# The second block of a two-block network: what its engines wait for, and when its rows and weights are loaded

### What does this kernel compute?

```python
for i in range(DEPTH):                                   # DEPTH = 2
    h = rms_norm_2(x, norm_g[i])
    proj = h @ w_in[i]                                   # 1024 x 4096
    rq, rk, rv, rz, mq, mk, mv, mz = jnp.split(proj, cuts, axis=-1)     # 512 columns each
    r_out = retention(rotary(heads(rq, RET_HEADS), pos), rotary(heads(rk, RET_HEADS), pos),
                      heads(rv, RET_HEADS), ret_norm_g[i])              # 4 heads, centred and normed per head, times the gain
    r_out = jax.nn.silu(rz.astype(f32)) * r_out
    q_m = rms_norm_2(heads(mq, MOBA_HEADS), q_norm_g[i])
    k_m = rms_norm_2(heads(mk, MOBA_HEADS), k_norm_g[i])
    m_out = moba(q_m, k_m, heads(mv, MOBA_HEADS), rel_bias)             # 4 heads; 256 rows are one block: causal attention
    m_out = jax.nn.silu(mz.astype(f32)) * m_out
    y = jnp.concatenate([r_out, m_out], axis=-1).astype(x.dtype) @ w_out[i]
    x = x + y
    gate = jax.nn.sigmoid((rms_norm_2(x) @ w_ple_gate[i]).astype(f32))
    e = rms_norm_2(p[i] @ w_ple[i], ple_norm_g[i]).astype(f32)          # p[i]: 256 x 256
    x = x + (gate * e).astype(x.dtype)
```

### What does the change do?

The barriers inside the second block and between its layers are replaced by waits on the operations whose data is needed. The first two chunks of `w_in_2` of each layer are asked for as soon as their buffers are free, which is before `peer10` ends for layer 0. The gain rows, the transposed `p` and the embedding weights of both layers are loaded at the block's start. GpSimd's copies before the heads are gone: TensorE turns the inputs from `big` directly. The embedding product stands directly behind the heads, in PSUM banks of its own, and its norm is made before the residual. The retention norm is made for each pair of heads; its gain is multiplied into the silu gate beforehand. The gate's product is used in pieces of 512 columns. The diff, with longer removed parts left out (they stand in the functions above):

```diff
--- before.py
+++ after.py
...
-        self.pT = self.big[:, 3, 256:768].rearrange("p (k n) -> p k n", k=2)
+        self.pT = [self.big[:, 3, 256 + 512 * i:768 + 512 * i].rearrange("p (k n) -> p k n", k=2) for i in range(2)]
+        self.ple_w = [[self.bb[:, 2048 * i + 1024 * c:2048 * i + 1024 * (c + 1)].rearrange("p (k n) -> p k n", k=2) for c in range(2)]
+                      for i in range(2)]
...
+    def in2_sp(self, sp, i, chunks):
+        for c in chunks:
+            self.load_w(sp, c % 2, [(self.wk(c % 2), self.columns("w_in_2", i, self.in2_cols(c).start // BANK))], (f"in2{i}", "mm", c, 1), f"in2{i}", c)
     def second_sp(self, sp, i):
...
+        d, g = self.d, self.small[:, 128:384]
+        self.in2_sp(sp, i, range(2))
+        if i == 0:
+            self.after(sp, "peer10")
+            for n in range(2):
+                self.load_row(sp, n, d["norm_g_2"][n:n + 1, :], f"norm2nd{n}", 0)
+        else:
+            sp.wait_ge(self.dve, "qk ready", 0)
...
-        self.load_row(sp, 4, d["ret_norm_g_2"][i:i + 1, :], "ret gain", i)
-        self.load_row(sp, 3, d["ple_norm_g_2"][i:i + 1, :], "ple gain", i)
         if i == 0:
...
+            self.tables_in.inc(sp.e.dma_start(self.rot2, d["rot2"]))
+            self.tables_in.inc(sp.e.dma_start(self.decay, d["decay"]), "tables 2")
+            for n in range(2):
+                self.load_row(sp, 4 + n, d["ret_norm_g_2"][n:n + 1, :], "ret gain", n)
+                self.load_row(sp, 3 - n, d["ple_norm_g_2"][n:n + 1, :], "ple gain", n)
+                self.p_in.inc(sp.e.dma_start(self.pT[n], d["pT"][n].rearrange("(k p) n -> p k n", p=P)))
+                for c in range(2):
+                    ins = sp.e.dma_start(self.ple_w[n][c], self.columns("w_ple_2", n, c))
+                    if n and c:
+                        self.p_in.inc(ins, "p")
+                    else:
+                        self.p_in.inc(ins)
+        self.in2_sp(sp, i, range(2, 8))
+        sp.wait_ge(self.pe, "heads", i, 1, "pv", 1)
         self.residual_sp(sp, f"out2{i}", "w_out_2", i, 1)
         self.linear_sp(sp, f"gate2{i}", 2, lambda c: self.columns("w_ple_gate_2", i, c), last=1)
-        self.linear_sp(sp, f"ple2{i}", 2, lambda c: self.columns("w_ple_2", i, c), kc=2, last=1)
...
         if i:
-            self.after(pe, "second0")
+            pe.wait_ge(self.act, "gate20", "out", 1, 1)
         pe.wait_ge(self.dve, f"norm2nd{i}", "normed")
...
         self.linear_pe(pe, f"in2{i}", self.lhs, [0, 1], 8, self.act)
-        self.end(pe, f"in2{i}")
-        self.after(pe, f"in2{i}")
+        pe.wait_ge(self.dve, "qk ready", i)
+        pe.wait_ge(self.act, f"in2{i}", "out", 7, 1)
         self.heads2_pe(pe, i)
-        self.end(pe, f"heads{i}")
-        self.after(pe, f"heads{i}")
+        self.ple_pe(pe, i)
+        pe.wait_ge(self.act, "ple out", i, 1, 1)
         pe.wait_ge(self.dve, "mixed 2", i)
...
+    def ple_bank(self, c, t):
+        return 4 * c + 2 + t
+    def ple_pe(self, pe, i):
+        pe.wait_ge(self.p_in, "p")
+        for c in range(2):
+            for t in range(2):
+                for k in range(2):
+                    ins = pe.e.matmul(self.ps[:, self.ple_bank(c, t), :], self.pT[i][:, k, t * P:(t + 1) * P], self.ple_w[i][c][:, k, :],
+                                      start=k == 0, stop=k == 1)
+                pe.inc(ins, "ple", i, c, t)
     def second_act(self, act, i):
         if i:
-            self.after(act, "second0")
+            act.wait_ge(self.dve, "second h", 0)
         self.norm_act(act, f"norm2nd{i}", [0, 1])
...
                 act.inc(act.e.copy(self.big[:, t, self.in2_cols(c)], self.ps[:, (c % 2) * 2 + t, :]), f"in2{i}", "out", c, t)
+        act.wait_ge(self.dve, "qk ready", i)
         for t in range(2):
...
+            act.inc(act.x.activation(self.silu2(t), self.z2(t), ACT.Tanh, scale=0.5), "silu tanh", i, t)
         self.heads2_act(act, i)
-        self.end(act, f"heads{i}")
-        self.after(act, f"heads{i}")
+        for c in range(2):
+            for t in range(2):
+                act.wait_ge(self.pe, "ple", i, c, t)
+                act.inc(act.e.copy(self.merged[:, 2 + t, c * BANK:(c + 1) * BANK], self.ps[:, self.ple_bank(c, t), :]), "ple out", i, c, t)
+        self.transposed_act(act, f"m2T{i}", 2, self.xT)
+        junk = self.tmp[:, 0:2, :].rearrange("p a b -> p (a b)")
         for t in range(2):
-            act.wait_ge(self.dve, "centred", i, t)
-            act.inc(act.e.activation(self.tmp[:, t, :], self.merged[:, t, 0:BANK], ACT.Square), "centred squares", i, t)
-        self.transposed_act(act, f"m2T{i}", 2, self.xT)
+            act.inc(act.x.activation(junk, self.merged[:, 2 + t, :], ACT.Square, accum_out=self.small[:, 10 + t:11 + t]))
+        act.mark("ple squares", i)
...
+    def silu2(self, t):
+        return self.tmp[:, 2 - 2 * t:4 - 2 * t, :]
...
     def second_dve(self, dve, i):
-        if i:
-            self.after(dve, "second0")
-        else:
+        if not i:
             self.after(dve, "peer10")
         mixed = lambda t: self.merged[:, t, :]
-        self.norm_dve(dve, f"norm2nd{i}", [0, 1], mixed, (0, 1, 2), False)
+        self.norm_dve(dve, f"norm2nd{i}", [0, 1], mixed, (i, None, None), False)
...
         dve.wait_ge(self.gain_in, "qk gain 2", i)
...
+        dve.mark("qk ready", i)
+        dve.wait_ge(self.row_in[4 + i], "row", "ret gain", i)
         for t in range(2):
-            dve.mark("silu free", i, t)
-            sg = self.tmp[:, 2:4, :]
+            sg, z = self.silu2(t), self.z2(t)
             dve.wait_ge(self.act, "silu tanh", i, t)
             dve.inc(dve.x.tensor_scalar(sg, sg, 0.5, 0.5, ALU.mult, ALU.add))
-            dve.inc(dve.x.tensor_tensor(self.z2(t), self.z2(t), sg, ALU.mult))
-        self.end(dve, f"in2{i}")
-        self.after(dve, f"in2{i}")
+            dve.inc(dve.x.tensor_tensor(z, z, sg, ALU.mult))
+            dve.inc(dve.x.tensor_tensor(z[:, 0, :], z[:, 0, :], self.bc[:, 4 + i, 0:BANK], ALU.mult))
         self.heads2_dve(dve, i)
...
+        dve.mark("mixed 2", i)
+        e, s = self.merged[:, 2:4, :], self.small[:, 10:12]
+        dve.wait_ge(self.row_in[3 - i], "row", "ple gain", i)
+        dve.wait_ge(self.act, "ple squares", i)
+        dve.inc(dve.x.tensor_scalar(s, s, 1.0 / D, EPS, ALU.mult, ALU.add), "ple norm", i, "mean")
+        dve.wait_ge(self.pool, "ple norm", i, "rstd")
         for t in range(2):
...
+            dve.inc(dve.x.scalar_tensor_tensor(out=e[:, t, :], in0=e[:, t, :], scalar=self.small[:, 10 + t:11 + t], in1=self.bc[:, 3 - i, :],
+                                               op0=ALU.mult, op1=ALU.mult))
         self.residual_dve(dve, f"out2{i}", [0, 1], None)
         dve.wait_ge(self.pe, f"m2T{i}", "turn", 3)
         self.norm_dve(dve, f"norm ple{i}", [0, 1], mixed, None, False)
...
+        for c in range(2):
+            cols = slice(c * BANK, (c + 1) * BANK)
+            for t in range(2):
+                gate, hh = self.big[:, t, cols], self.h[:, t, cols]
+                dve.wait_ge(self.act, f"gate2{i}", "out", c, t)
+                dve.inc(dve.x.tensor_scalar(gate, gate, 0.5, 0.5, ALU.mult, ALU.add))
+                dve.inc(dve.x.tensor_tensor(gate, gate, e[:, t, cols], ALU.mult))
+                dve.inc(dve.x.tensor_tensor(hh, hh, gate, ALU.add))
+        dve.mark("second h", i)
         self.end(dve, f"second{i}")
...
-                st = self.w[s][:, 0:1024].rearrange("p (a d) -> p a d", a=8)
-                pe.wait_ge(self.pool, *key, "staged", s, 3)
                 if pair:
...
                     for j in range(4):
-                        ins = pe.e.transpose(self.ps[:, 4 * s + b, j * P:(j + 1) * P], st[:, 4 * b + j, :], self.ident[:, :])
+                        first = 2 * D * b + BANK * (j // 2) + pair * 256 + s * P
+                        ins = pe.e.transpose(self.ps[:, 4 * s + b, j * P:(j + 1) * P], self.big[:, j % 2, first:first + P], self.ident[:, :])
                     pe.inc(ins, *key, "turn", s, b)
             for s in range(2):
                 T = self.w[s][:, 1024:2048].rearrange("p (b n) -> p b n", b=2)
...
                 for b in range(2):
                     act.wait_ge(self.pe, *key, "turn", s, b)
                     act.inc(act.e.copy(T[:, b, :], self.ps[:, 4 * s + b, :]), *key, "turned", s, b)
+            if pair:
+                self.ret_squares_act(act, i, 0)
             for s in range(2):
                 sm3 = self.w[s][:, 2560:3072].rearrange("p (q k) -> p q k", q=2)
                 mx = self.small[:, 400 + 8 * s:408 + 8 * s]
...
                     first = half * BANK + pair * 256 + s * P
                     act.inc(act.e.copy(self.merged[:, 0:2, first:first + P],
                                        self.ps[:, B + 1, half * 256:(half + 1) * 256].rearrange("p (n d) -> p n d", n=2)), *key, "o", s, half)
+        self.ret_squares_act(act, i, 1)
+    def ret_squares_act(self, act, i, pair):
+        act.wait_ge(self.dve, "heads", i, pair, "centred")
```

(59 more changed lines are left out.)

### What does the profiler show before the change?

How to read it: one execution, slowest core, us unless ns; L and a number is a source line. 1 busy time by engine, 2 the same in 40 slices (tenths; PEclk the granted TensorE clock), 3 DMA queues, 4 the chain that set the end, 5 groups by cost and what they waited for, 6 DMA issues and landing times.

```text
span 4230.2 us, 28473 instructions
## 1 busy us (share of the span) xinstructions
PE 3274.3 (77%) x10226; PEld 1382.4 (33%) x10226; DVE 1961.6 (46%) x4413; ACT 378.6 (9%) x923; POOL 1546.2 (37%) x1607
## 2 busy tenths in 40 slices
PE   8989879777888887678877779786466656696786
PEld 3463344422442325322222213445111111144343
DVE  0051043767666644656665422345666665212132
ACT  1000041011000001000000010131000000002121
POOL 0010000455655652566666600003566666400000
PEclk9989989877999998889989889998778878797998
DMA  4134314887999997899999964216799999832312
GB/s 181 61 119 181 154 70 169 331 306 287 408 406 404 403 379 263 339 402 411 403 408 412 380 257 159 91 60 262 301 363 369 366 360 373 318 122 80 123 66 96
DMA packets 257129, 1125.38 MB, mean 266 GB/s; under 512 B 29552, under 2 KB 34672, under 8 KB 237788
## 3 DMA queue, kind: packets, MB, share of 16 engines
q0 software_dynamic: 221184, 805.40, 49.4%
q1 hardware_dynamic: 32380, 312.82, 19.1%
q10 hardware_dynamic: 3424, 5.34, 0.3%
HBM read 1117.06 MB, written 6.40 MB: 266 GB/s over the span
## 4 chain that ended last, share of the span: by engine, by line
PE 44%; DVE 21%; DMA 12%; issue 8%; POOL 7%; another core or an unknown queue 5%; ACT 2%; SPq 1%; DVEq 0%; ACTq 0%; POOLq 0%
PE ps L228 15%; DVE big L1994 9%; POOL big L2025 7%; DMA big<-in_u,xT 5%; PE ps L1854 5%; PE ps L587 4%; PE ps L1793 4%; DMA big<-in_v,xT 4%; PE ps L342 4%; DMA w<-in_w_in 2%; PE ps L599 1%; PE ps L527 1%; PE ps L749 1%; PE ps L1412 1%
## 5 line engine op out<-in xcount | busy, mean ns | idle before, releaser
L1854 PE MATMUL ps<-big,bc 128*32 128x512 f32 x3072 | 1056.0, 698 | 338.4 <-DMA big<-in_v,xT 216.5
L1994 DVE CUSTOM_DVE_ANT_0 big<-big,ps 128x1024 f32<-128x1024 f32 x768 | 920.9, 1213 | 249.6 <-DMA big<-in_u,xT 226.5
L2025 POOL DMA_INDIRECT big<-in_u,xT x768 | 731.3, 952 | 629.5 <-issue 205.7
L2025 POOL DMA_INDIRECT big<-in_v,xT x768 | 732.3, 953 | 406.2 <-issue 200.6
L228 PE MATMUL ps<-w,xT 128*128 128x512 f32 x1408 | 612.8, 597 | 19.7 <-DMA w<-in_w_in 13.1
L1854 PEld LDWEIGHTS ps<-big,bc 128*32 128x32 f32 x3072 | 192.8, 119 | 1079.1 <-issue 555.8
L228 PEld LDWEIGHTS ps<-w,xT 128*128 128x128 f32 x1408 | 268.7, 192 | 359.0 <-issue 346.9
L342 PE MATMUL ps<-w,small 128*2 128x512 f32 x384 | 184.4, 637 | 41.3 <-DMA w<-in_w_mod 40.6
L467 POOL TENSOR_TENSOR small<-small 128x32 f32<-128x32 f32 (+1 forms) x8 | 33.2, 4156 | 486.1 <-DVE small L438 334.8
L1793 PE MATMUL ps<-tmp,w 128*128 128x256 f32 x768 | 179.7, 395 | 14.7 <-issue 12.4
L587 PE MATMUL ps<-w,xT 128*128 128x512 f32 x384 | 172.9, 610 | 17.0 <-DMA w<-in_w_in 15.3
(11 more groups left out here) (296 smaller groups left out, 3121.3 us busy)
## 6 DMA issues: line engine op xcount, KB each, us to landing
w<-in_w_in SPq DMA_DIRECT2D x58, 2048.0 KB
w<-in_w_mod SPq DMA_DIRECT2D x24, 2048.0 KB
w<-in_w_conv SPq DMA_DIRECT2D x24, 1536.0 KB
w<-in_peer_wq SPq DMA_DIRECT2D x12, 2048.0 KB
w<-in_w_out SPq DMA_DIRECT2D x10, 2048.0 KB
w<-in_conv_out_w SPq DMA_DIRECT2D x6, 2048.0 KB
big<-in_u,xT POOLq DMA_INDIRECT x768
big<-in_v,xT POOLq DMA_INDIRECT x768
```

Source lines behind the costliest of these rows:

```text
L1854: ins = pe.e.matmul(self.ps[32 * g:32 * g + 32, 2 + half, :], p["diag"][part % 2][:, 256 * g + 32 * m:256 * g + 32 * m + 32], p["ring"][:, ...
L1994: dve.inc(dve.e.tensor_tensor_reduce(out=row, in0=row, in1=p["xc"], scale=1.0, scalar=0.0, op0=ALU.mult, op1=ALU.add, accum_out=p["hid"][t ...
L2025: ins = pool.e.indirect_dma_start(p["ring"][:, slot, :], None, table, bass.IndirectOffsetOnAxis(index, 0))
```

### How long did it take before?

| | before |
|---|---|
| median of the timed runs | 4240.99 us |
| time of the profiled execution, and its span | 4231.58 us, 4230.2 us |
| mean granted TensorE clock | 0.882 |
| TensorE / VectorE / ScalarE / GpSimd busy | 77% / 46% / 9% / 37% of the span |
| first block's last expert stage ends | at about 3679 us of the span |
| second block, first layer / second layer | about 278 us / 273 us |

### Did it help?

The kernel now needs 1.7% less time.

The changed kernel takes 4159.22 us (median of 9 runs, 4148.95 to 4180.04) where the kernel before takes 4231.23 us (median of 10 runs). The ratio is 0.9827 with a 95% interval of 0.9803 to 0.9851: 72 us less. The prediction said 4179 us, 4164 to 4194; the time lies 5 us under that range.

A forecast was written before the change was run, and what follows sets the result against it. TensorE's projections set the second block's time, with idle gaps between them. Savings of 31.5 us per layer, together 63, less 1 for the loads ahead, from 4241 gave 4179 us, range 4164 to 4194.

The forecast's parts named there:

- the term for the stretch behind the heads: Last head to `w_out_2`: 18 us hold 3.7 us of matmul; embedding product 9 or 10 us there; saving 5 and 4.
- Tails: At each layer's end, 21 us shrink to one tanh and three short VectorE operations, 3 us: saving 18 per layer.
- From `w_in_2` to the first scores: Before the heads, the 8 us without a matmul go, gating running beside the turning: saving 7.5 us per layer.
- Within the heads: VectorE centres the first pair and waits for its squares behind the second pair's copies: costing 2 us per layer.
- Into the layers: Layer starts: first, weight load of 12.64 us moved earlier, saving 3; second, 12.9 us shrink to about 9, saving 4.
- The danger named: Expert stage: early load disturbs the gather stream, stretching some 680 us by a tenth, giving 4247 us; chance of slower 0.01.
- The 1 us charged for it: Start of the expert stage: loading 4 MB early, with DMA 52% busy over 40 us, costs about 1 us.

### Why was the prediction right in most of its mechanisms and too small in its sum?

The measured outcome, 72 us less, has one main cause: the embedding product and its norm no longer stand alone at the end of each layer but behind the heads, where TensorE would have stood idle for VectorE's norm. The tail after the gate's product fell from 20.5 to 2.5 us in both layers, 36 us of the 70 that the traces show. That this part carries half the gain was measured from both sides: with the embedding product, its norm and its sum put back alone, the changed kernel's second block was 39 us longer (4190.8 us, ratio 0.9928 to the kernel before, against 0.9827 for the change), and with them moved alone, barriers kept, the kernel before was 33 us faster (4204.2 against 4237.0 us). The rest comes chiefly from waits on data in place of barriers, in front of the heads and behind them: with the barriers put back alone the second block took 32 us more (4185.6 us, ratio 0.9905).

The prediction added up what each stretch between the large products would lose. Its step that failed is the term for the stretch behind the heads: it priced the embedding product at the lower clock and saved 9 us there, where the traces show 16.7. Point by point, predicted against the two traces, both layers together:

- Tails: 36 predicted, 36 measured. The step was right to the tenth, and so was its reason: what is left is one tanh and three short VectorE operations.
- From `w_in_2` to the first scores: 15 predicted, 14.3 measured (7.9 and 6.4). With all barriers put back the stretch was 13.1 and 13.5 us in place of 7.4, so the barrier was the cause of 5.7 and 6.1 of them; VectorE's gates are now made while TensorE turns the inputs. The remaining 2.2 and 0.3 us go with GpSimd's copies, which took 1.44 us in front of the turning, and the clock; no run tried the copies alone.
- Within the heads: a loss of 4 predicted, 1.4 measured (28.1 and 27.5 us for 27.1). Most of the first pair's centring and squares hides beside the second pair's copies; with the norm made for all heads at once behind them, the heads were 1.5 and 0.4 us shorter.
- Behind the heads: 9 predicted, 16.7 measured (18.7 to 10.35 us in each layer). This is the term that was mis-sized. I put the embedding product at 9 or 10 us at the lower clock, and let its copy and 3.7 us of turning follow. That the product sets the length, and not the norm beside it, was right: the norm ends 0.6 us before the product's last copy. But the product took 6.88 us, at a granted clock of 1.00. It follows the last pair's products without a gap: in the first layer the clock had been 0.55 in the 4.3 us before, in which TensorE was busy throughout, and in the second it was at 1.00 for 2.0 us already. The turning, with the clock up, took 2.8 us with its copies in place of 4.3. Where barriers put 7 idle us in front of the product, it took 9.25 and 9.79 us: the figure I had put in belongs to a kernel that still waits there.
- `w_out_2` in the first layer: not in the sum, 2.3 us saved, since it began at full clock (27.75 us for 30.02). The gate's product in the second layer lost 2.1 us by beginning at the low one, 0.50 in its first 4 us. Such losses move from product to product between kernels; the 2.3 and the 2.1 are luck, one each way.
- Into the layers: 3 and 4 predicted, 1.9 and 2.9 measured. The reason given for the first, the weight load of 12.64 us that the chain ended with, was wrong: beside it bias, norm and turns ended only 0.4 us earlier, and 1.5 of the 1.9 us are the bias product at a higher clock (5.20 to 3.69 us). Loaded late again, the weights were on nobody's path, and the start was 1.7 us longer by the bias product alone. Into the second layer, two things ended later before: the weights, asked for behind five small loads, and the norm's gain row, for which VectorE waited 4.0 us.
- The danger named, that 4 MB loaded early would slow the gathers, was not seen: the last expert stage took 789 to 810 us in five kernels with the early load and 798 to 801 in three without, one execution each. The 1 us charged for it can't be told in that spread.

The sum was 62 us where the traces give 70: 7.7 too little behind the heads, 2.6 too much charged within them and 1 for the early load, against 2.9 too much hoped for at the starts and in front of the scores; the rest is products at another clock. The other half of the miss is the level it was taken from: 4241 us was the median of three runs, the same kernel's median over ten is 4231. From there the forecast would have been 4169, and a range of the same width, 4154 to 4184, would have held the measured 4159. Of the 20 us between 4179 and 4159, 10 are the level, 8 the sum, and 2 the difference between the traces' 70 and the medians' 72.

On TensorE's clock the Trainium skill, in "TensorE: Matmul & The Clock Gate", section "Part 1: The HAM clock gate", says that the engine runs at 1.2 GHz until it has been kept busy, and then at 2.4. The traces agree for the first layer: a granted clock of 0.50 in the first 2.0 us of the busy stretch in front of the product (0.55 over its 4.3 us), and 1.00 for the product that follows it directly. No part of the sum rests on that page.

### What carries over to other kernels?

Look for the stretch in which the bottleneck engine waits for another, and for independent work that stands alone elsewhere: moved there it is free up to the length of the wait, and it takes the whole chain of small operations behind it along (here 7 us of product and 11 of norm and gating per layer). Price such work by the clock of its new place, that is by whether the engine is busy just before it (6.88 us here behind other products, 9.25 and 9.79 behind 7 idle us). And replace a barrier in front of an engine that has something else to do; where the same operations would be waited for anyway, as between these layers, it costs next to nothing (10.6 us for 10.5). That a load stands last in the chain of waits doesn't say what it costs: here the work beside it ended 0.4 us earlier.

### What did the runs show of the hardware?

Extra work shortened a stretch: 16 matmul instructions (6.9 us) in a wait that lasted longer anyway raised the granted clock from 0.70 to 1.00 and cut the stretch from 11.3 to 9.7 us in both layers: the turning at its end, which had run at a granted clock of 0.51 and 0.50, took 2.8 us in place of 4.3. The whole kernel's time did not change beyond its interval (4188.8 for 4190.8 us). Some products of 64 instructions took 29.7 to 30.3 us in place of 27.75, beginning at the low clock, and the stretch before them does not tell which: behind 18.7 us with 3.7 of matmul the product took 30.0 us in the first layer of the kernel before and 27.75 in the second, and behind 10 us with 3.7 of matmul the gate's product took 27.75 and 29.8 in the changed one. Loading 4 MB of weights more in 80 us at the start of the expert stage, among them 20 us in which the DMA engines had been 87% busy before and were busy throughout then, left the expert stage within its spread of 20 us.
